# Weight tiles split once: the first block stores both parts of each tile in device memory, later blocks load them

## The diff under test

Only the first block still loads raw tiles and splits them. SP then stores both parts of each half, 512 KB together, in an internal tensor of device memory, `w_kept`. In the later blocks SP loads the two parts of each half tile in one transfer of 512 KB straight into the place where PE reads them, as soon as PE has finished the half that stood there, at quarters 2 and 0 of an earlier tile (`LOAD_AT`). PE then waits for that transfer (`w_here`) in place of the split. The raw buffers lie in the part of `v_b` that is not read in the first block; the copies of values kept for the next block therefore come at the end of that block.

```diff
+LOAD_AT = (2, 0)
...
-    w_raw = [sb(f"w_raw{i}", [P, KT * P]) for i in range(2)]
-    w_hi = [sb(f"w_hi{i}", [P, KT * P], FP32R) for i in range(2)]
-    w_lo = [sb(f"w_lo{i}", [P, KT * P], FP32R) for i in range(2)]
+
+    w_tile = [sb(f"w_tile{i}", [P, 2, 2, BLK], FP32R) for i in range(2)]
...
+    w_raw = [at(f"w_raw{i}", [P, KT * P], FP32, v_b_at + 4 * KT * P * i) for i in range(2)]
...
+    def w_hi(n, half):
+        return w_tile[n % 2][:, half, 0, :]
+
+    def w_lo(n, half):
+        return w_tile[n % 2][:, half, 1, :]
+
+    def w_slot(n, half):
+        return n % 2 * 2 + half
+
+    def w_row(n, k):
+
+        c = slice(k % TT * P, (k % TT + 1) * P)
+        return w_hi(n, k // TT)[:, c], w_lo(n, k // TT)[:, c]
+
+    def wait_weights(eng, b, n, half):
+
+        if isinstance(b, int) and b == 0:
+            eng.wait_ge(w_split, 2 * n + half + 1)
+        else:
+            eng.wait_ge(w_here[w_slot(n, half)], b * (8 * NW) + (16 * (n // 2 + 1) - 8 * NW))
...
-            def load_w(b, n):
-
+            def load_raw(n):
+
+                if n >= 2:
+                    sp.wait_ge(w_split, 2 * n - 2)
+                sp.dma_start(w_raw[n % 2][:, :], w[n]).then_inc(w_in[n % 2], 16)
+
+            def store_split(n):
+
+                for half in range(2):
+                    sp.wait_ge(w_split, 2 * n + half + 1)
+                    sp.dma_start(w_kept[n, :, half, :, :],
+                                 w_tile[n % 2][:, half, :, :].bitcast(FP32)).then_inc(w_stored[w_slot(n, half)], 16)
+
+            def load_split(b, n, half):
+
+                wait_tile_used(sp, b, n - 2, half)
                 if n >= NW:
-                    b, n = b + 1, n - NW
-                g = b * NW + n
-                if not (isinstance(b, int) and g < 2):
-                    sp.wait_ge(w_split, 2 * g - 2)
-                sp.dma_start(w_raw[n % 2][:, :], w[n]).then_inc(w_in[n % 2], 16)
+                    if isinstance(b, int) and b == 0:
+                        sp.wait_ge(w_stored[w_slot(n, half)], 16 * (NW // 2))
+                    n -= NW
+                sp.dma_start(w_tile[n % 2][:, half, :, :].bitcast(FP32),
+                             w_kept[n, :, half, :, :]).then_inc(w_here[w_slot(n, half)], 16)
...
-                    if step[0] == "mm" and step[2] == 0 and not (last and step[1] + 2 >= NW):
-                        load_w(b, step[1] + 2)
+                    if step[0] == "mm" and step[2] == 0 and first:
+                        store_split(step[1])
+                        if step[1] + 2 < NW:
+                            load_raw(step[1] + 2)
+                    if step[0] == "mm" and step[2] in LOAD_AT:
+                        n = step[1] + (2 if step[2] else 1)
+                        if n >= NW and not last or n < NW and not first:
+                            load_split(b, n, 0 if step[2] else 1)
...
+                if first:
+                    for slot in range(4):
+                        sp.wait_ge(w_stored[slot], 16 * (NW // 2))
...
-            def split_lo(b, n, half):
-
-                if n >= NW:
-                    b, n = b + 1, n - NW
-                c = half_tile(half)
-                pool.wait_ge(w_hi_done, b * (2 * NW) + (2 * n + half + 1))
-                pool.tensor_tensor(w_lo[n % 2][:, c], w_raw[n % 2][:, c], w_hi[n % 2][:, c].bitcast(FP32),
+            def split_lo(n, half):
+
+                pool.wait_ge(w_hi_done, 2 * n + half + 1)
+                pool.tensor_tensor(w_lo(n, half), w_raw[n % 2][:, half_tile(half)], w_hi(n, half).bitcast(FP32),
                                    ALU.subtract).then_inc(w_split, 1)
+
+            def keep_values(s):
+
+                c = (s - PAIRS) * P
+                pool.tensor_copy(v_b[:, 0:TT, c:c + P], v_b[:, TT:2 * TT, c:c + P]).then_inc(values_kept, 1)
...
+                if first:
+                    pool.wait_ge(w_split, 2 * NW)
+                    for s in ORDER:
+                        if s >= PAIRS:
+                            keep_values(s)
...
-                    pe.wait_ge(w_split, b * (2 * NW) + (2 * n + c // 2 + 1))
+                    wait_weights(pe, b, n, c // 2)
...
-            def split_hi(b, n, half):
-
-                if n >= NW:
-                    b, n = b + 1, n - NW
-                c = half_tile(half)
-                wait_tile_loaded(act, b, n)
-                if not (isinstance(b, int) and b == 0 and n < 2):
-                    wait_tile_used(act, b, n - 2, half)
-                act.activation(w_hi[n % 2][:, c], w_raw[n % 2][:, c], ACT.Copy).then_inc(w_hi_done, 1)
+            def split_hi(n, half):
+
+                act.wait_ge(w_in[n % 2], 16 * (n // 2 + 1))
+                if n >= 2:
+                    wait_tile_used(act, 0, n - 2, half)
+                    act.wait_ge(w_stored[w_slot(n, half)], 16 * (n // 2))
+                act.activation(w_hi(n, half), w_raw[n % 2][:, half_tile(half)], ACT.Copy).then_inc(w_hi_done, 1)
...
-                    if kind == "mm" and step[2] in SPLIT_AT:
+                    if kind == "mm" and step[2] in SPLIT_AT and first:
                         n, half = split_at(step)
-                        if not (last and n >= NW):
-                            split_hi(b, n, half)
+                        if n < NW:
+                            split_hi(n, half)
...
+    args["w_kept"] = nc.dram_tensor("w_kept", (NW, P, 2, 2, BLK), FP32, kind="Internal").ap()
```

More of the change, by code:

```diff
@@ L315 @@
 NROPE = PAIRS + 1
-KEEP_NO = numbered(PLAN, ("keep_k", "keep_v"))
+KEEP_NO = numbered([s for s in PLAN if s[0] == "keep_k" or s == ("keep_v", PAIRS - 1)], ("keep_k", "keep_v"))
 NKEEP = len(KEEP_NO)
+VALUES_NO = numbered([s for s in PLAN if s[0] == "keep_v" and s[1] >= PAIRS], ("keep_v",))
 NUNIT = 2 * SETS * TT
@@ L360, with program @@
 check_ring()
-def program(nc, x, x_t, w, near, far, sinks, norm_g, final_g, gate_b, rope_tab, perm, eye, out):
+def program(nc, x, x_t, w, w_kept, near, far, sinks, norm_g, final_g, gate_b, rope_tab, perm, eye, out):
     off = [(nc.sbuf_base + 63) // 64 * 64]
@@ L377, in program @@
     h_lo = sb("h_lo", [P, KT, BLK], FP32R)
-    w_raw = [sb(f"w_raw{i}", [P, KT * P]) for i in range(2)]
-    w_hi = [sb(f"w_hi{i}", [P, KT * P], FP32R) for i in range(2)]
-    w_lo = [sb(f"w_lo{i}", [P, KT * P], FP32R) for i in range(2)]
+    w_tile = [sb(f"w_tile{i}", [P, 2, 2, BLK], FP32R) for i in range(2)]
     k_b = sb("k_b", [P, PAIRS, 2 * BLK])
+    v_b_at = off[0]
     v_b = sb("v_b", [P, 2 * TT, PAIRS * P])
+    w_raw = [at(f"w_raw{i}", [P, KT * P], FP32, v_b_at + 4 * KT * P * i) for i in range(2)]
     k_a = sb("k_a", [P, P + BLK])
@@ L464, in program @@
     w_split = sem("w_split")
+    w_stored = [sem(f"w_stored{i}") for i in range(4)]
+    w_here = [sem(f"w_here{i}") for i in range(4)]
     w_half_used = sem("w_half_used")
@@ L504, in program @@
     kept = sem("kept")
+    values_kept = sem("values_kept")
     x_came = [sem(f"x_came{i}") for i in range(2)]
@@ L533, in half_tile @@
     def half_tile(half):
-        return slice(half * (KT // 2) * P, (half + 1) * (KT // 2) * P)
+        return slice(half * BLK, (half + 1) * BLK)
+    def w_hi(n, half):
[12 more added lines that the diff above has]
+            eng.wait_ge(w_here[w_slot(n, half)], b * (8 * NW) + (16 * (n // 2 + 1) - 8 * NW))
     def split_at(step):
@@ L578, in a_begin @@
         return P if first and t == 0 else CHUNK
-    def wait_tile_loaded(eng, b, n):
-        eng.wait_ge(w_in[n % 2], 16 * (b * (NW // 2) + (n // 2 + 1)))
     def early_half(n):
@@ L635, in wait_kept @@
     def wait_kept(eng, b, kind, s):
-        eng.wait_ge(kept, (b - 1) * NKEEP + (KEEP_NO[(kind, s)] + 1))
+        if kind == "keep_v" and s >= PAIRS:
+            eng.wait_ge(values_kept, (b - 1) * PAIRS + (VALUES_NO[(kind, s)] + 1))
+        else:
+            eng.wait_ge(kept, (b - 1) * NKEEP + (KEEP_NO[(kind, s)] + 1))
     def blocks(eng, body):
@@ L681, in _ @@
             sp.dma_start(ident[:, :], eye).then_inc(ident_in, 16)
-            load_w(0, 0)
+            load_raw(0)
             for i in range(2):
                 sp.dma_start(xt[:, xt_part(i), :], x_t[0][:, xt_part(i), :]).then_inc(xt_in[i], 16)
-            load_w(0, 1)
+            load_raw(1)
             for dst, src in ((perm_raw[:, :], perm), (g_out[:, :], final_g), (bias[:, 0:8, :], near), (far_sb[:, :], far),
@@ L730, in _ @@
             pool.memset(k_b[:, :, 0:BLK], 0.0).then_inc(zeroed, 1)
-            pool.memset(v_b[:, 0:TT, :], 0.0).then_inc(zeroed, 1)
-            pool.wait_ge(zeroed, 5)
+            pool.wait_ge(zeroed, 4)
             def rsqrt(which, t, n, got, got_count, mid, done, count):
@@ L747, in rsqrt_row @@
                 rsqrt(1, t, 1, o_ssq, b * TT + (t + 1), o_var, o_rstd, b * TT + (t + 1))
-            def split_lo(b, n, half):
-                if n >= NW:
-                    b, n = b + 1, n - NW
-                c = half_tile(half)
-                pool.wait_ge(w_hi_done, b * (2 * NW) + (2 * n + half + 1))
```

(35 more changed lines are left out.)

## The computation

```python
h = rms_norm(x, norm_g)
proj = einsum('bsd,de->bse', h, w_in)                # 5376 columns
(qa, ka, va, za, qb, kb, vb, zb, ga, gb) = split(proj)
ya = swa_sink_attention(rope(qa), rope(ka), va, sinks) * silu(za)      # window of 128 keys
yb = chunked_relpos_attention(qb, kb, vb, rel_bias) * silu(zb)         # own chunk and 8 before
merged = sigmoid(ga + gate_bias[0]) * (ya @ w_br_a) + sigmoid(gb + gate_bias[1]) * (yb @ w_br_b)
out = rms_norm(x + merged @ w_out, final_g)
```

## Where the time went without the edit

| | before |
|---|---|
| median of 3 runs | 3420.35 us (3419.06 to 3421.56) |
| the profiled execution's own time | 3421.02 us |
| its span in the profile | 3419.2 us |
| PE busy | 3342.8 us (98%) |
| ACT busy | 1422.4 us (42%), of it w_hi copies 574.4 us |
| POOL busy | 1309.1 us (38%), of it w_lo subtractions 1210.3 us |
| DVE busy | 1482.7 us (43%) |
| DMA | 319.53 MB, mean 93 GB/s |
| clock granted to PE | 0.999 |

### Its profile

One profiled execution on the slowest core, in us unless ns is written; L12 is line 12 of the kernel. 1 busy time (PEld: TensorE's weight loads), 2 busy tenths in 40 slices (PEclk: granted clock), 3 DMA queues, 4 the chain that ended last, 5 costly groups with the idle time before them and its releaser, 6 DMA issues.

```text
span 3419.2 us, 48305 instructions
## 1 busy us (share of the span) xinstructions
PE 3342.8 (98%) x16328; PEld 2496.7 (73%) x16328; DVE 1482.7 (43%) x3097; ACT 1422.4 (42%) x2969; POOL 1309.1 (38%) x1087
## 2 busy tenths in 40 slices
PE   7999999999999999999999999999999999999998
PEld 6667876678766787667876678766787667876676
DVE  4662355513555135551355513555135551355512
ACT  4443444434444344443444434444344443444432
POOL 3334542344423454234542345423454234542244
PEclk9999999999999999999999999999999999999999
DMA  4212431124311242112421225211242112521123
GB/s 156 62 62 88 171 99 50 62 87 167 99 51 62 86 169 97 55 61 83 173 93 55 61 83 173 93 56 62 81 172 94 56 61 83 173 94 55 56 82 116
DMA packets 97782, 319.53 MB, mean 93 GB/s; under 512 B 9984, under 2 KB 26624, under 8 KB 95360
## 3 DMA queue, kind: packets, MB, share of 16 engines
q1 hardware_dynamic: 97536, 316.34, 28.5%
HBM read 299.52 MB, written 16.78 MB: 93 GB/s over the span
## 4 chain that ended last, share of the span: by engine, by line
PE 84%; issue 7%; DVE 5%; POOL 2%; ACT 1%; DMA 0%; DVEq 0%; POOLq 0%; SPq 0%; ACTq 0%
PE acc L909 16%; PE acc L911 14%; PE acc L910 14%; PE ps_o L1004 6%; PE ps_pt L973 5%; PE sc L953 3%; PE sc L909 3%; PE sc L911 3%; PE sc L910 3%; POOL w_lo L755 2%; PE sc L944 2%; PE sc L853 2%; PE sc L852 2%; PE sc L851 2%; PE sc L876 1%
## 5 line engine op out<-in xcount | busy, mean ns | idle before, releaser
L755 POOL TENSOR_TENSOR w_lo<-w_raw,w_hi 128x512 fp32r<-128x512 f32 x928 | 1210.3, 1310 | 2048.1 <-ACT w_hi L1058 2046.9
L909 PE MATMUL acc<-h_hi,w_hi 128*128 128x512 f32 x2432 | 1012.1, 416 | 15.5 <-DVE q L1316 15.5
L911 PE MATMUL acc<-h_hi,w_lo 128*128 128x512 f32 x2432 | 953.1, 392 | 0.0
L910 PE MATMUL acc<-h_lo,w_hi 128*128 128x512 f32 x2432 | 950.4, 391 | 0.0
L1058 ACT ACTIVATE w_hi<-w_raw 128x512 fp32r<-128x512 f32 x928 | 574.4, 625 | 393.1 <-DMA w_raw<-w 118.0
L909 PEld LDWEIGHTS acc<-h_hi,w_hi 128*128 128x128 f32 x2432 | 456.4, 188 | 228.5 <-issue 146.5
L911 PEld LDWEIGHTS acc<-h_hi,w_lo 128*128 128x128 f32 x2432 | 456.4, 188 | 101.7
L910 PEld LDWEIGHTS acc<-h_lo,w_hi 128*128 128x128 f32 x2432 | 458.1, 188 | 75.4
L1146 ACT ACTIVATE probs_b<-sc,negm 128x640 f32<-128x640 f32 x256 | 202.9, 794 | 390.3 <-DVE negm L1263 390.2
L1153 ACT ACTIVATE probs_t<-ps_pt 128x512 f32<-128x512 f32 (+1 forms) x272 | 150.7, 554 | 264.7 <-PE ps_pt L973 264.7
L1288 DVE SCALAR_TENSOR_TENSOR part<-th,sc 128x512 f32<-128x512 f32 x64 | 43.9, 686 | 467.9 <-PE sc L911 467.7
(11 more groups left out here) (140 smaller groups left out, 3916.4 us busy)
## 6 DMA issues: line engine op xcount, KB each, us to landing
w_raw<-w SPq DMA_DIRECT2D x464, 512.0 KB, 3.5
rows<-x SPq DMA_DIRECT2D x36, 512.0 KB, 7.4
xt<-x_t SPq DMA_DIRECT2D x16, 1024.0 KB, 10.0
out<-rows SPq DMA_DIRECT2D x32, 512.0 KB, 2.8
x_in<-x SPq DMA_DIRECT2D x28, 512.0 KB, 5.5
cs<-rope_tab SPq DMA_DIRECT2D x8, 512.0 KB, 4.3
bias<-near SPq DMA_DIRECT2D x1, 1024.0 KB, 13.5
g_out<-final_g SPq DMA_DIRECT2D x1, 512.0 KB, 11.6
```

The source lines that it names most:

```text
L755: pool.tensor_tensor(w_lo[n % 2][:, c], w_raw[n % 2][:, c], w_hi[n % 2][:, c].bitcast(FP32), ALU.subtract).then_inc(w_split, 1)
L909: pe.matmul(dst[:, :], hi, src_hi[:, k, :], start=begin, stop=False)
L910: pe.matmul(dst[:, :], hi, src_lo[:, k, :], start=False, stop=False)
L911: mm = pe.matmul(dst[:, :], lo, src_hi[:, k, :], start=False, stop=end)
```

## On the chip

Run time went up by 1.6%.

| | median | range | runs |
|---|---|---|---|
| before | 3420.59 us | 3419.06 to 3421.56 | 4 |
| after | 3474.61 us | 3473.70 to 3477.27 | 4 |

The ratio is 1.0160 (95% interval 1.0148 to 1.0172): 54 us slower.

A forecast was written before the change was run, and what follows sets the result against it. TensorE, busy 98% of the span, was taken to bound the kernel. From 3420 us, minus 17 us of waits, plus 10 us lost to traffic (about 1 us in each of six blocks, 4 us in the first), gave 3413 us, range 3388 to 3445.

The forecast's parts named there:

- 17 us won in waits of PE: TensorE's waits ending with ScalarE or VectorE, about 34 us in seven blocks, may halve without the 0.62 us copies: minus 17 us.
- 4 us lost in the first block: First block, which also stores 1 MB a tile: 4 us lost where the next block's rows are fetched.
- 1 us in each of six blocks: Where the next block's rows are fetched: 1.9 MB more, 5 us of transfer, against slack; about 1 us lost per block.
- slack of 4.5 us: Weight halves in the row-fetch stretch: asked for 8.0 us ahead of use, landing in 3.5 us when the queue is free.
- The case that the forecast had named as the strongest against it: Halves queue behind row fetches in one queue: 5 us lost in six blocks, 4 us in the first, 9 us regained: 3445 us.
- 9 us back from the waits: In the strongest case for a slower kernel, TensorE's waits give back only 9 us.

## Afterwards

### Why the prediction was wrong

The kernel took 3474.61 us, 54 us more than before; 3413 us had been forecast, with 3445 us at the upper end. The forecast had three terms: 17 us won in waits of PE, 6 us lost in six blocks where the next block's rows are fetched, and 4 us lost in the first block. Below, losses are counted from the start times of the same matmuls in the traces of the two kernels. The output projection is the last eight weight tiles of each of the eight blocks, and a half is half a weight tile, both parts, 512 KB in one transfer.

**The main cause.** The change doubles the weight traffic, from 0.5 to 1 MB a tile, and in the output projection that meets the fetch of 6 MB of rows for the residual and the next block, which with the single weight traffic of before already filled the 16 DMA engines (share 1.03 at 387 GB/s). Halves of weight tiles then land later than PE needs them. 42.5 of the 54.3 us between the two traces were lost in the eight output projections, 33.2 of them in the six middle blocks. With half the weight bytes loaded, and all else as in the change, the kernel took 3434.8 us and lost 11.4 us there, 8.0 of them in the first block, whose traffic that edit leaves as it is; with the 2 MB of residual rows not fetched it took 3455.4 us and lost 20.5 us there. The last block of the changed kernel is a third witness: it fetches only the 2 MB of residual rows, has the same buffers and, up to its last two tiles, the same weight traffic, and lost 0.5 us in its output projection where the six blocks ahead of it lost 4.1 to 7.6 us each. So the loss needs the doubled bytes and the burst together: with the bytes halved most of it goes, with a third of the burst left out half of it. All of this was seen with the shallower buffering of the change (a load goes straight to the place where PE reads, with no raw buffer ahead of it), so it is not shown that bytes and burst would be enough without that.

**The step that failed first: 1 us in each of six blocks.** The prediction had seen the engines full in the output projection (share 1.03 at 387 GB/s) and had the right amount, 1.9 MB more or 5 us of transfer. It then set a slack of 4.5 us against it (a half is asked for 1.5 tiles, 8.0 us, ahead of its use and lands in 3.5 us when the queue is free), and expected 1 us to be left. The six blocks lost 33.2 us, 5.5 us each. The slack was taken from a landing time of 3.5 us, a median over the whole run, in which most transfers find free engines; in this stretch, by the prediction's own reading, they were full. There halves of 512 KB took 6.1 us:

A view of DMA issues of the changed kernel, from 1240 to 1295 us (KB each, median us to landing):

```profile
w_tile<-w_kept SPq DMA_DIRECT2D x16, 512.0 KB, 6.1
x_in<-x SPq DMA_DIRECT2D x4, 512.0 KB, 7.1
rows<-x SPq DMA_DIRECT2D x4, 512.0 KB, 10.2
xt<-x_t SPq DMA_DIRECT2D x2, 1024.0 KB, 9.8
```

Of the halves PE waited for, two in the second block took 9.3 and 11.1 us by the chain of waits. And 1.5 tiles of notice was not true of every half: the fourth tile reads both halves from its first quarter, so its second half has one tile of notice. When the rows were asked for later, 1 MB of them came to stand ahead of that half; its wait grew from at most 0.7 to between 5.0 and 6.0 us and the kernel took 3491.5 us.

The case that the forecast had named as the strongest against it, 5 us lost in each of six blocks, came true in its size. Its reason, halves in line behind the row fetches in the one queue, holds only for a small part: with those fetches moved to ACT's own queue the kernel took 3467.9 us, 6.7 us less, and halves still took 6.3 us to land. Its time of 3445 us was too low because it counted on 9 us back from the waits and 4 us in the first block, and had no term for the gate tile below.

**The gain of 17 us was not there.** The forecast was that waits of PE that end with ACT or DVE would halve once the copies of 0.62 us were off ACT. These waits, in five groups (for q, probs_t, y_lo, turned and whole), were 38.4 us before and 38.0 us after. With no weight loads in the later blocks at all, so that only the removal of the splitting was left, the kernel took 3424.9 us, still not under 3420.5 us; those waits stood at 37.6 us, and the seven later blocks together gained 4.8 us, most of it elsewhere. The longest wait for q in the third block of the changed kernel shows why for the largest group; in the fourth block DVE has the same order of work, and the other waits were not read back. This is the timeline of DVE (start us, duration, line, operation; in brackets the idle time ahead and what ended it):

```profile
989.78 0.68 DVE L1356 TENSOR_TENSOR pre_lo<-pre,pre_hi 128x512 fp32r<-128x512 f32 x1
...
993.58 0.11 DVE L1304 MEMSET sc<- 64x64 f32 x1 [1.73 <-PE sc L1007]
993.71 0.43 DVE L1307 TENSOR_TENSOR sc<-sc,bias 128x256 f32<-128x256 f32 x1
994.18 0.82 DVE L1315 TENSOR_REDUCE negm<-sc 128x1 f32<-128x640 f32 x1
...
995.21 0.43 DVE L1307 TENSOR_TENSOR sc<-sc,bias 128x256 f32<-128x256 f32 x1
995.68 0.82 DVE L1315 TENSOR_REDUCE negm<-sc 128x1 f32<-128x640 f32 x1
996.42 0.68 DVE L1368 TENSOR_TENSOR q<-acc,cs 128x512 f32<-128x512 f32 x1
```

and PE's first matmul behind q:

```profile
997.15 0.50 PE L963 MATMUL acc<-h_hi,w_tile 128*128 128x512 f32 x1 [1.62 <-DVE q L1368]
```

DVE first waits 1.73 us for scores of PE, then shapes two score tiles and takes their maxima, and only then, from 996.4 us, makes q. ACT's parts are far ahead of that: it ended `pre_hi` at 986.95 us, and DVE took it up at 989.78 us, behind two other score tiles. In the kernel before a split of 0.63 us did stand in front of ACT's `pre` at this place; it used up time that DVE did not have free anyway, and DVE waited for the same scores (1.72 us). That an engine has less to do says nothing of a wait until the chain has been read back and the removed work found on it.

**The first block: 8.8 us in its output projection, where 4 us were forecast** in all. It stores 1 MB and loads 0.5 MB a tile there, beside the same burst of fetches, and its waits (4.2 and 2.4 us) end with the split on POOL, behind a raw tile that came late: by the chain of waits one of them took 11.5 us to land. With no weight loads in the later blocks it lost as much (8.7 us in the whole first block), so this loss is the first block's own. With the 2 MB of residual rows not fetched its output projection lost 4.7 us; what part the stores have was not tried.

**Not foreseen: about 1.7 us in each of seven blocks at a gate tile that follows the first branch tile (the first product of the branch outputs), 11.7 us.** SP asked for half 1 of that tile, which has to wait for the end of the first branch tile, before half 0, whose place was free; so both were issued at the end of the branch tile and landed 5 us later, 1.4 to 1.6 us after PE needed the first. With half 0 asked for one quarter earlier, and nothing else changed, the kernel took 3463.0 us, 11.7 us less. This part has nothing to do with the burst of fetches; it is an order of issue, and it shows at the doubled bytes alone: with half the bytes loaded these waits fell from 10.4 to 0.2 us in all. Before, a load waited only for a split that had been done long ago, so SP's order did not matter.

**What remains open.** The burst was made smaller by leaving rows out, not spread well: the one try at spreading it put a transfer in a worse place. Whether an order exists in which the doubled traffic fits beside all fetches wasn't tried. A deeper ring of weight buffers wasn't tried either, so the share of the shallower buffering is known only at the old traffic: the kernel with half the bytes lost 3.4 us in the output projections of the six middle blocks. There is room for a better order by an estimate. This is the whole output projection of the third block before (columns as in the page before: stretch, busy us of PE, PE's weight loads, DVE, ACT and POOL, granted clock, DMA share, GB/s):

```profile
1227.60:1271.60 44.00, 44.00 (x198) 36.25 (x196) 22.87 (x27) 18.45 (x32) 21.81 (x18) 1.00 0.68 249
```

Eight tiles at 0.52 MB more add 4.2 MB, which over 44 us makes 345 GB/s, less than the 387 GB/s that were measured in the burst. So the engines could carry it over the whole output projection, if it were asked for evenly; the fetches are all asked for in the first 11 of its 32 quarters. No run shows such an order.

### What to carry to other kernels

Precomputing a result and loading it back trades engine time for bytes; price it in the stretch where the DMA engines are fullest, with the landing times of that stretch, and give it credit only for removed work that the chain of waits shows in front of the bottleneck engine. When loads go straight into the buffer that the matrix engine reads, their issue is tied to that engine's progress: check for each load how long ahead of its use it can be issued, the ones needed earliest first, and what the issuing queue meets before it. A second issuing queue helps little where the engines behind it are full: here it gave back 6.7 of 54 us.

### What the runs showed of the hardware

The clock granted to TensorE fell after waits in the middle of a busy kernel. In the third block of the changed kernel PE waited 2.85 us, until 1258.8 us; around it the granted clock was:

```profile
1254.00:1258.00 4.00, 1.97 (x9) 1.31 (x7) 0.00 (x0) 1.54 (x4) 0.00 (x0) 1.00 1.04 398
1258.00:1262.00 4.00, 3.19 (x9) 2.53 (x10) 0.00 (x0) 0.63 (x1) 0.00 (x0) 0.72 0.99 356
1262.00:1266.00 4.00, 4.00 (x17) 3.24 (x16) 0.39 (x1) 1.67 (x4) 1.21 (x2) 0.86 1.02 411
```

The clock went from 2.4 to 1.2 GHz just after the matmuls had begun again. In that time a matmul started every 0.43 us in place of 0.23, and the two stretches lack 0.28 x 4 + 0.14 x 4 = 1.7 us of full clock: that is what the fall cost beside the wait itself. The changed kernel had three (in the first, third and seventh block; one more at the very end stands in the kernel before too), about 5 of its 54 us. They came after waits of 4.2, 2.85 and 2.5 us; its other waits for weights in the middle of the run, of 2.4 us and less, were followed by none. With the residual rows not fetched, one of 2.36 us was. In the kernel with the rows asked for later, where the waits were 5 to 6 us, five of the six falls in blocks 2 to 7 lasted twice as long; in its third block 5 us ran wholly at 1.2 GHz:

```profile
1270.00:1275.00 5.00, 4.66 (x11) 3.72 (x12) 0.69 (x1) 0.00 (x0) 0.00 (x0) 0.50 1.01 413
```

A wait in a kernel that is otherwise dense can cost more than its length.

DVE did some of its work faster once POOL had less to do. An operation of DVE that makes the low part of h, before and after (count: shortest/median/longest ns, first and last start in us):

```profile
L1199 DVE TENSOR_TENSOR h_lo<-xt,h_hi x64: 676/1122/1783, 15.5 to 2973.2; 128x512 fp32r<-128x512 f32 x64
L1251 DVE TENSOR_TENSOR h_lo<-xt,h_hi x64: 678/683/1472, 15.4 to 3021.8; 128x512 fp32r<-128x512 f32 x64
```

Clearer still is the product `pre<-pre,cs`: before, the 24 that ran beside no subtraction on POOL took 691 to 694 ns each, and the 16 that ran beside one, wholly or in part, 1600 to 1619 ns. After, 38 ran beside none and took 691 to 695 ns, the two that ran beside one 1607 and 1612 ns. So taking work off POOL came with 82.7 us less for DVE as well; PE gained little by it, since its waits for DVE stayed. No run changed this overlap alone.
